# A decoder step's state space turns: B's convolution and silu moved later in the turn, exponentials moved ahead of them

**Profiler page.** One profiled execution on the slowest core, in us unless ns is written; L12 is line 12 of the kernel. 1 busy time (PEld: TensorE's weight loads), 2 busy tenths in 40 slices (PEclk: granted clock), 3 DMA queues, 4 the chain that ended last, 5 costly groups with the idle time before them and its releaser, 6 DMA issues.

```text
span 2457.2 us, 50185 instructions
## 1 busy us (share of the span) xinstructions
PE 2421.8 (99%) x19713; PEld 2363.8 (96%) x19713; DVE 1856.6 (76%) x3053; ACT 1391.8 (57%) x2388; POOL 731.7 (30%) x672
## 2 busy tenths in 40 slices
PE   8999999999999999999999999999999999999998
PEld 8999999889999989999999999999999997999998
DVE  8979767988888888978876988875235438988875
ACT  7757553645555556757665767664222227767663
POOL 1222233444454532222223222224322321222222
PEclk9999999999999998999999999999999999999999
DMA  6677743123333325677665676763443334677762
GB/s 191 163 169 172 167 119 114 47 95 106 105 101 102 97 88 132 167 160 172 159 146 128 161 168 165 173 150 124 157 141 124 136 110 105 161 170 163 173 149 89
DMA packets 105558, 339.00 MB, mean 138 GB/s; under 512 B 13648, under 2 KB 17232, under 8 KB 87056
## 3 DMA queue, kind: packets, MB, share of 16 engines
q1 hardware_dynamic: 53808, 242.38, 30.0%
q0 software_dynamic: 51552, 93.87, 22.7%
HBM read 223.04 MB, written 19.32 MB: 99 GB/s over the span
## 4 chain that ended last, share of the span: by engine, by line
PE 92%; DVE 4%; DMA 1%; ACT 1%; issue 0%; SPq 0%; DVEq 0%; ACTq 0%
PE ps L1627 17%; PE ps L1625 17%; PE ps L1635 17%; PE ps L1523 7%; PE ps L1531 7%; PE ps L1524 7%; PE ps L1644 2%; PE ps L1645 2%; PE ps L1652 2%; PE ps L1966 1%; PE ps L1967 1%; PE ps L1968 1%; PE ps L1574 1%; DMA sb_lw<-sb_rawf 1%; PE ps L1564 1%; PE ps L1565 1%
## 5 line engine op out<-in xcount | busy, mean ns | idle before, releaser
L1627 PE MATMUL ps<-sb_ual,sb_hw 128*128 128x288 f32 x2240 | 612.8, 295 | 0.0
L1625 PE MATMUL ps<-sb_uah,sb_hw 128*128 128x288 f32 x2240 | 609.5, 295 | 0.2
L799 POOL DMA_DIRECT2D sb_lw<-sb_rawf x328 | 282.2, 866 | 961.6 <-ACT sb_lw L970 944.9
L1625 PEld LDWEIGHTS ps<-sb_uah,sb_hw 128*128 128x128 f32 x2240 | 420.9, 188 | 0.9 <-issue 0.7
L1627 PEld LDWEIGHTS ps<-sb_ual,sb_hw 128*128 128x128 f32 x2240 | 421.2, 188 | 0.0
L1635 PE MATMUL ps<-sb_uah,sb_lw 128*128 128x288 f32 x2240 | 384.8, 293 | 1.1 <-DMA sb_lw<-sb_rawf 1.0
L782 POOL TENSOR_TENSOR sb_wl<-sb_raw,sb_wh 128x1024 fp32r<-128x1024 f32 (+1 forms) x106 | 259.2, 2449 | 412.6 <-ACT sb_wh L939 399.0
L1523 PE MATMUL ps<-sb_uh,sb_wh 128*128 128x288 f32 x1360 | 374.2, 302 | 0.4 <-DVE sb_zs L2707 0.2
L1524 PE MATMUL ps<-sb_ul,sb_wh 128*128 128x288 f32 x1360 | 366.6, 296 | 0.0
L1635 PEld LDWEIGHTS ps<-sb_uah,sb_lw 128*128 128x128 f32 x2240 | 327.9, 188 | 2.3 <-DMA sb_lw<-sb_rawf 1.8
L1523 PEld LDWEIGHTS ps<-sb_uh,sb_wh 128*128 128x128 f32 x1360 | 255.7, 188 | 10.3 <-issue 7.0
(11 more groups left out here) (357 smaller groups left out, 5118.2 us busy)
## 6 DMA issues: line engine op xcount, KB each, us to landing
sb_lw<-sb_rawf POOLq DMA_DIRECT2D x358, 256.0 KB, 3.7
sb_rawf<-w_ffn_in SPq DMA_DIRECT2D x87, 1024.0 KB, 5.0
sb_rawf<-w_ffn_so SPq DMA_DIRECT2D x32, 1024.0 KB, 5.0
sb_raw<-w_ssd SPq DMA_DIRECT2D x64, 512.0 KB, 3.6
sb_raw<-w_att SPq DMA_DIRECT2D x40, 512.0 KB, 3.7
sb_rawf<-w_ffn_out SPq DMA_DIRECT2D x32, 384.0 KB, 3.1
sb_h<-state SPq DMA_DIRECT2D x8, 1024.0 KB, 4.9
ssm_sample<-sb_h SPq DMA_DIRECT2D x8, 1024.0 KB, 4.8
```

Source lines behind the costliest of these rows:

```text
L799: pool.dma_start(slot(lw, p), rawf[:, s % 2, i * BL:(i + 1) * BL], accum_op=ALU.add).then_inc(ld_in[i], 16)
L1625: pe.matmul(out, w[:, k * P:(k + 1) * P], high[k], start=begins and k == 0, stop=False, skip_group_check=True)
L1627: pe.matmul(out, w[:, k * P:(k + 1) * P], low[k], start=False, stop=False, skip_group_check=True)
```

**Timings so far.**

- time, median of 3 runs: 2459.82 us (2458.48 to 2465.0)
- span of the profiled execution: 2457.2 us
- TensorE busy: 2421.8 us (99%)
- VectorE busy: 1856.6 us (76%)
- ScalarE busy: 1391.8 us (57%)
- GpSimd busy: 731.7 us (30%)
- chain that ended last: PE 92%, DVE 4%, DMA 1%, ACT 1%

**Reference program.**

```python
proj = u @ w_in                                   # z (gate), x/B/C, dt
xc = conv_b + sum(xpad[:, k:k + l] * conv_w[k] for k in range(CONV_W))
xc = jax.nn.silu(xc)                              # x, B (bm), C (cm)
a_cum = jnp.cumsum(dt * a, axis=2)
decay = jnp.exp(jnp.where(causal, seg, -jnp.inf))
cb = jnp.einsum('bcqgn,bcsgn->bcqsg', cm, bm)
y_diag = jnp.einsum('bcqsgj,bcsgjp->bcqgjp', cb[..., None] * decay * dt[:, :, None], x)
...                                               # states carried from chunk to chunk, y_off
gz = (y.reshape(b, l, D_INNER) * jax.nn.silu(z.astype(f32))).reshape(b, l, SSD_GROUPS, D_INNER // SSD_GROUPS)
gz = gz * lax.rsqrt(jnp.mean(gz * gz, axis=-1, keepdims=True) + EPS)
return gz @ w_out, new_conv, new_ssm
```

**Patch.** Only orders change. On VectorE B's convolution leaves the end of the turn before and is cut in two around the first `back` of its own turn. On ScalarE the first `exp_cum` goes ahead of the weight's high part, B's silu and the second gate silu leave the end of the turn before; B's silu stands behind all exponentials, just ahead of C's, and the gate's silu behind the first tap of the next group (in the last turn: ahead of the last two high parts).

```diff
+                    exp_cum(0)
                     if last:
                         high_part(0, 8, U_TAIL + 1, UW)
                     elif not first:
                         proj(0)
-                    for j in range(HPG):
+                    for j in range(1, HPG):
                         exp_cum(j)
...
                     nc.scalar.activation(s2, s2, ACT.Exp).then_inc(es_done, 1)
+                    conv_out(g, 2)
+                    conv_out(g, 3)
                     if not last and not first:
                         high_part(g, 8, U_LOOP + 3, UW)
-                    if first:
-                        conv_out(g, 2)
-                    conv_out(g, 3)
                     act.wait_ge(t_mm, g * 4 + 3)
                     nc.scalar.copy(bt[:, :], ps[:, 7, :]).then_inc(turned_out, 1)
                     if last:
+                        gate_out(g, 1)
                         high_part(0, 8, U_TAIL + 2, UW)
                         high_part(0, 8, U_TAIL + 3, UW)
                     else:
                         tap(g + 1, 0)
-                        if first:
-                            gate_out(g, 1)
-                        else:
+                        gate_out(g, 1)
+                        if not first:
                             proj(2)
...
                     if not last:
                         gate_out(g + 1, 0)
-                        conv_out(g + 1, 2)
-                        gate_out(g + 1, 1)
...
                     if not first:
-                        for m in range(4):
+                        conv(g, 2, 0)
+                        back(g - 1, 0)
+                        conv(g, 2, 1)
+                        for m in range(1, 4):
                             back(g - 1, m)
...
                     if not last:
-                        conv(g + 1, 2)
                         ahead(5)
```

**Forecast.** The prediction took TensorE to bound the state space turns. Terms: -2.0 us for the gate tile wait and +1.8 us for the new wait, say -0.5 us with the clock, giving 2459.3 us, range 2454.5 to 2464 us.

**Outcome.** Slower: a run takes 0.52% more time than it did.

| | before | after |
|---|---|---|
| time, median of 4 runs | 2459.15 us | 2472.16 us (2469.9 to 2473.64) |
| ratio, with its 95% interval | | 1.0052 (1.0039 to 1.0064) |
| span of the profiled execution | 2457.2 us | 2471.8 us |
| TensorE busy | 2421.8 us | 2426.2 us |
| VectorE / ScalarE / GpSimd busy | 1856.6 / 1391.8 / 731.7 us | 1854.2 / 1394.7 / 737.4 us |

The kernel became slower by 13.0 us. In the changed kernel's profile lines have moved by two or so: L2696 is a step of the convolution, L2705 the taking out of a gate tile, L2725 a residual add, L1964 to L1966 the deferred tile's matmuls, L1762 the matmuls that open a turn, L782 GpSimd's low part of a weight.

The account below looks back on a forecast made before the run.

Parts of the forecast that it names:

- What bounds the turns: Middle state space turns: TensorE sets the pace, busy 66.50 of 66.50 us; the change removes no work or wait there.
- ScalarE's idle time: ScalarE's exponentials before B's silu: up to 4.78 us of idle time gained in a turn, off the path.
- The danger that the forecast named: Transposes wait for B's silu, over 1 us later than reckoned: 1.2 us in each of seven turns, about 2468 us; slower: 0.04.
- +0.25 us a turn for the new wait: TensorE's fourth tile waits for the second deferred add behind two convolution steps: about 0.25 us in seven turns, +1.8 us.
- The gain in turn 1: First middle turn: TensorE's wait for the gate tile behind B's convolution falls, -2.0 us, perhaps a little more.
- margin of 1 us for the silu: B's silu, now behind the exponentials on ScalarE, expected about 1 us before the transposes need it.

**Why the prediction was wrong.**

The forecast was 2459.3 us, no change, within 2454.5 to 2464; measured were 2472.16 us.

**The main cause.** The change puts two steps of B's convolution, on VectorE, between the adding of the first and of the second deferred output tile, and TensorE's fourth tile waits for the second add. In that place the steps run beside GpSimd's subtraction for a weight's low part (2.41 us). Each step reads two operands from SBUF and GpSimd's subtraction does too; the steps get hardly anywhere until it ends, and take 3.53 us together instead of 1.82. TensorE, busy for 66.4 of 66.4 us of a turn before, then waits up to 1.8 us, and a turn grows by about 2.1 us. With GpSimd's subtraction held back until the convolution was done, and nothing else altered, the steps took 1.82 us, the turns 66.8 us, and the kernel 2461.82 us: 10.3 of the 13.0 us came back. In the profiled executions turns 1 to 7 took 458.4 us before, 469.4 us after, and 458.0 us with GpSimd held back.

**What bounds the turns: right.** The forecast said that TensorE sets the pace, and that ScalarE's idle time is worth nothing. With ScalarE's new order alone the kernel took 2458.46 us, a ratio of 1.0004 (0.9995 to 1.0014). The danger that the forecast named, B's silu coming too late for the transposes in all seven turns, with 2468 us as the price, did not arise: TensorE waited for that silu in turn 1 alone. That the time came out near that figure says nothing for it.

**The step that failed: +0.25 us a turn for the new wait.** The place of the wait was right, and so was the rule by which it was reckoned: start of the first add, plus its time, plus the two steps, plus the second add, against the start of the fourth tile. The two steps were entered with 1.75 us, taken from a place where GpSimd was idle. They took 3.53, and TensorE's wait was 1.8 us in a turn, seven times what was said; over seven turns it was 10.9 us where the sum had 1.8. With GpSimd's subtraction held back, the fourth tile started 0.24 us late, which is the forecast's term.

The trace of the kernel before already held the two facts that were needed. GpSimd's low part stood at 637.11 to 639.52 in the middle turn, inside the gap that the steps were to fill (with ScalarE's new order it began a microsecond earlier, still there). And VectorE's instructions with two SBUF operands were long beside GpSimd in it already. In its timeline L2698 is a convolution step and L2814 a product, both on VectorE; L782 is the subtraction for a low part and L870 four products, both on GpSimd:

```profile
652.81 1.94 DVE L2698 SCALAR_TENSOR_TENSOR sb_acc<-sb_xp,sb_cw,sb_acc 128x600 f32<-128x600 f32 x1 [0.18 <-ACT sb_acc L1270]
657.52 2.47 DVE L2814 TENSOR_TENSOR sb_sg<-sb_sg,sb_cbm 128x512 f32<-128x512 f32 x1
660.88 0.68 DVE L2814 TENSOR_TENSOR sb_sg<-sb_sg,sb_cbm 128x512 f32<-128x512 f32 x1
...
637.11 2.41 POOL L782 TENSOR_TENSOR sb_wl<-sb_raw,sb_wh 128x1024 fp32r<-128x1024 f32 x1 [6.72 <-ACT sb_wh L939]
651.56 5.57 POOL L870 TENSOR_TENSOR sb_er<-sb_er,sb_xc 128x512 f32<-128x512 f32 x4
657.08 2.36 POOL L782 TENSOR_TENSOR sb_wl<-sb_raw,sb_wh 128x1024 fp32r<-128x1024 f32 x1
```

One step of 0.83 us took 1.94 beside L870, one product of 0.68 took 2.47 beside L782. An add of 0.76 us, which reads one operand from PSUM, kept its 0.76 us in the same gap at 637.38. That is why the gap looked free: what stood in it did not mind GpSimd.

The Trainium skill, page "SBUF — State Buffer", section "Who interferes with whom", says it as a rule: a VectorE instruction with two SBUF inputs contends with a GpSimd instruction that reads SBUF, and one with at most one SBUF input, outside the two-port modes, does not. The traces agree on both: 3.53 against 1.82 us for the steps, 0.76 against 0.76 us for the add. The section "SBUF: two separate sides" adds that whoever starts first holds the shared ports for its whole instruction; here GpSimd started 0.51 us ahead of the steps, and they ended 1.63 us after it. In the same turn of the changed kernel one pair came in the other order: VectorE's product started 0.20 us ahead and took 0.78 us, and it was GpSimd's subtraction that grew, to 2.85 us from 2.41.

```profile
659.75 0.78 DVE L2815 TENSOR_TENSOR sb_sg<-sb_sg,sb_cbm 128x512 f32<-128x512 f32 x1
...
659.95 2.85 POOL L782 TENSOR_TENSOR sb_wl<-sb_raw,sb_wh 128x1024 fp32r<-128x1024 f32 x1
```

**The gain in turn 1: half right.** The forecast took off 2.0 us for TensorE's wait for the gate tile, and that wait did go. In its place came 1.4 us for B's silu at the transposes, and 0.3 us for the add, so the waits alone gave back 0.3 us. In that turn the weight came late from memory, ScalarE waited 1.9 us for it between the first exponential and the others, and B's silu now stands behind all of them. The forecast's margin of 1 us for the silu was reckoned in a middle turn, where the weight is there in time. That turn 2 nevertheless began 1.9 us earlier than before has other reasons. The changed kernel's execution was 0.3 us ahead before turn 1 began, and between 500 and 508 us, behind the wait for the gate tile, the granted clock was 0.79 in the kernel before (a mean between its levels of 2.4 and 1.2 GHz) and 1.00 after. The change need not be what kept it at 1.00: it was 1.00 too with ScalarE's order alone, where the 2.0 us wait had stayed and turn 2 began 1.65 us earlier.

**The clock, in one turn.** Of the six turns with a wait of up to 1.8 us for the add, one, from 770 us, was longer than the other turns of the loop by 1.5 us (70.0 for 68.5). After its wait of 1.78 us the granted clock fell from full speed, 2.4 GHz, towards 1.2 GHz, to a mean of 0.54 from 779 to 782 us:

```profile
770.00:777.00 7.00, 6.16 (x41) 5.45 (x40) 5.34 (x5) 6.45 (x20) 2.41 (x1) 1.00 0.80 303
779.00:782.00 3.00, 3.00 (x14) 2.50 (x13) 1.82 (x6) 1.32 (x2) 0.00 (x0) 0.54 0.00 0
786.00:790.00 4.00, 4.00 (x35) 4.00 (x34) 1.72 (x8) 3.43 (x8) 2.38 (x2) 1.00 0.26 72
```

In an earlier turn of the same execution the same wait of 1.78 us, up to 640.92 us, left the clock at 1.00 (from 637 to 645 us). Why it fell after one and not after the other stays open.

**The account.** These are differences between the two profiled executions, counted by the starts of the first matmuls. The changed kernel is 1.9 us ahead at turn 2, 9.9 us behind at turn 7, 11.9 us behind at the transposes of turn 7, and 10.8 us behind at the end of the layer, since three short waits in the last turn became shorter by 1.1 us together. (Turn 1 begins at 495.96 us in the kernel before, and takes 70.4 us there, not 66.4.) The spans differ by 14.6 us in the end. The last 3.8 us arise behind the state space layer, where the kernels have the same instructions. No wait in the profile accounts for them, and they are of the size by which executions differ there: that part took 1502.9 us in the profiled execution before the change, 1506.7 us after it, and 1504.0, 1504.7 and 1505.7 us in those of three variants of the new order (GpSimd held back, the two steps behind the adds, ScalarE's order alone). So about 11 us are shown to lie in the layer; whether any of the rest belongs to the change stays open.

**What to carry to other kernels.**

Before work is moved into a gap of VectorE, look at what GpSimd does in that gap, and at where the moved instruction reads: with both operands in SBUF it must be priced by a row that has GpSimd busy beside it, not by its time alone. An engine with 12 us of slack in a turn can still delay the one that has none, if a buffer's release stands behind what was moved. Count the slack at that release, not over the turn: here the second add was done at 638.14 and TensorE used its banks at 638.76, which left 0.6 us. And a margin reckoned in a steady turn has to be looked at again in the first one, where loads come late.

**What the runs showed of the hardware.**

That convolution steps with two SBUF operands all but stand still while GpSimd subtracts was not in the forecast: 1.82 us became 3.53 beside a subtraction of 2.41 us. Nor was it expected that copies with a single SBUF operand do the same: with the two steps moved behind the adds, one of 128x32 elements, 0.18 us alone, took 2.46 us beside GpSimd's low part. The page of the Trainium skill on "SBUF — State Buffer" counts copies among those that can take the shared ports in their two-port modes ("Who interferes with whom"), and that agrees; whether these two copies ran in such a mode no run here shows.
